# Routing of a top-4-of-32 expert layer, done tile by tile inside the output projection

**Profiler page.** The page is one execution under the profiler, slowest core; times in us unless marked ns, Lnnn a source line. Parts: engine busy times, 40 slices in busy tenths (PEclk is TensorE's granted clock), DMA queues, the critical chain, the costliest instruction groups (busy, mean ns, idle before and its releaser), DMA issues. The chain is left out here.

```text
span 2782.0 us, 35412 instructions
## 1 busy us (share of the span) xinstructions
PE 2311.3 (83%) x13331; PEld 2013.5 (72%) x13331; DVE 1810.8 (65%) x1721; ACT 1358.0 (49%) x1283; POOL 337.9 (12%) x224
## 2 busy tenths in 40 slices
PE   6989888678679786578844999999999999999962
PEld 6989778668667675578733787777777778777750
DVE  2217455458663343536445888889889888888848
ACT  2115454263252352123213676777777777777731
POOL 0000102016000000000222011101111111111104
PEclk8889998889877897789956999999999999999985
DMA  3213225661416434174125899999999999999953
GB/s 110 68 45 101 69 73 157 205 186 51 137 45 201 133 111 145 65 235 127 69 108 197 328 372 360 373 368 369 370 375 369 380 360 368 369 369 367 368 217 128
DMA packets 292410, 615.25 MB, mean 221 GB/s; under 512 B 25924, under 2 KB 186096, under 8 KB 258716
## 3 DMA queue, kind: packets, MB, share of 16 engines
q1 hardware_dynamic: 258988, 554.68, 55.4%
q0 software_dynamic: 12112, 34.30, 3.2%
q10 hardware_dynamic: 21216, 24.95, 2.6%
HBM read 549.86 MB, written 66.64 MB: 222 GB/s over the span
## 5 line engine op out<-in xcount | busy, mean ns | idle before, releaser
L2535 DVE TENSOR_TENSOR ew_lo<-ew_raw,ew_hi 128x2048 fp32r<-128x2048 f32 x384 | 874.8, 2288 | 146.0 <-ACT ew_hi L2584 144.9
L2584 ACT CAST ew_hi<-ew_raw 128x2048 fp32r<-128x2048 f32 x384 | 732.9, 1916 | 292.2 <-PE bank L2487 224.5
L363 PE MATMUL bank<-x_hi,p_hi 128*128 128x256 f32 (+1 forms) x1184 | 369.0, 312 | 85.2 <-DVE p_lo L341 61.8
L363 PE MATMUL bank<-x_lo,p_hi 128*128 128x256 f32 (+1 forms) x1184 | 355.8, 300 | 0.0
L363 PE MATMUL bank<-x_hi,p_lo 128*128 128x256 f32 (+1 forms) x1184 | 354.2, 299 | 0.0
L363 PEld LDWEIGHTS bank<-x_hi,p_hi 128*128 128x128 f32 x1184 | 246.9, 209 | 107.4 <-issue 74.6
L2487 PE MATMUL bank<-ew_hi,ex_hi 128*128 128x512 f32 x1024 | 279.5, 395 | 0.4 <-DVE ex_lo L2540 0.4
L2487 PE MATMUL bank<-ew_hi,ex_lo 128*128 128x512 f32 x1024 | 275.5, 391 | 0.0
L2487 PE MATMUL bank<-ew_lo,ex_hi 128*128 128x512 f32 x1024 | 275.0, 391 | 0.0
L363 PEld LDWEIGHTS bank<-x_lo,p_hi 128*128 128x128 f32 x1184 | 246.7, 208 | 1.6 <-issue 1.6
L363 PEld LDWEIGHTS bank<-x_hi,p_lo 128*128 128x128 f32 x1184 | 245.1, 207 | 0.0
(11 more groups left out here) (485 smaller groups left out, 3913.2 us busy)
## 6 DMA issues: line engine op xcount, KB each, us to landing
ew_raw<-in_moe_w SPq DMA_DIRECT2D x384, 1024.0 KB, 7.0
p_raw<-in_w_in SPq DMA_DIRECT2D x74, 512.0 KB
columns<-p_out ACTq DMA_DIRECT2D x74, 260.0 KB, 2.1
pa_w_raw<-in_w_in SPq DMA_DIRECT2D x10, 1024.0 KB
combine_arena<-choice_out SPq DMA_DIRECT2D x4, 2048.0 KB, 13.5
mg_gate<-columns SPq DMA_DIRECT2D x24, 260.0 KB, 4.4
cs_kv<-in_cache_kv_w SPq DMA_DIRECT2D x3, 2048.0 KB, 14.0
rows<-p_rows ACTq DMA_DIRECT2D x20, 256.0 KB, 2.4
```

What stands on the lines that cost most here:

```text
L363: last = pe.matmul(out[:, 0:b - a], w[:, i % 3, k, :], x[:, k, a:b], start=(k == 0 and j == 0), stop=(k == KT - 1 and j == 2))
L2535: dve.tensor_tensor(m.w_lo[:, p % RING, :], m.raw[:, p % RAW, :], m.w_hi[:, p % RING, :].bitcast(F32), ALU.subtract).then_inc(s_lo, 1)
L2584: act.copy(m.w_hi[:, p % RING, :], m.raw[:, p % RAW, :]).then_inc(s_hi, 1)
```

**Old kernel.**

| What | Value |
|---|---|
| Measured time, median of 3 | 2788.06 us (2787.62 to 2790.49) |
| The profiled execution's own time | 2783.66 us |
| Its span | 2782.0 us |
| PE busy | 2311.3 us (83%) |
| DVE busy | 1810.8 us (65%) |
| ACT busy | 1358.0 us (49%) |
| One 128x2048 subtraction in the experts, L2535, DVE | 2288 ns, x384 |
| Granted TensorE clock, mean | 0.895 |
| Moved from 1540 to 1700 us | 370 GB/s, DMA share 0.95 |
| PE busy from 1540 to 1700 us | 158.24 of 160 us |
| PE busy from 1412 to 1480 us | 23.58 of 68 us, clock 0.50 |

**Reference program.**

```python
merged = ga * (ya @ w_branch_a) + gb * (yb @ w_branch_b) + gc * (yc @ w_branch_c)
x = layernorm(ALPHA * x + merged @ w_out, ln1_g, ln1_b)
logits = x @ router_w + router_b
top_v, top_e = lax.top_k(logits, 4)
gates = softmax(top_v)
# each token goes to its 4 experts:
u = x @ w1[e] + b1[e]
glu, lin = minimum(u[..., ::2], 7), clip(u[..., 1::2], -7, 7)
y += gate * ((glu * sigmoid(1.702 * glu) * (lin + 1)) @ w2[e] + b2[e])
out = layernorm(ALPHA * x + y, ln2_g, ln2_b)
```

**Change tried.** The stage `route` is gone. Its work stands in `project_out`: for tile c, from tile 2 on, the logits of tile c-2 go ahead of the first half of tile c on TensorE and its ranks go between the two halves; choices, places and shares of tile c-2 are on VectorE, the exponentials on ScalarE and the scatters on GpSimd. Tiles 3 and 4 are routed behind the last half. The split of the experts' bias rows moves into `merge`, into memory that `xT` takes later. The first six weight loads move to the start of `experts`.

```diff
 def merge(...):
+            sp.dma_start(b1r, t["moe_b1"][0]).then_inc(s_b1, 16)
...
+                if n == KT + 3:                       # ScalarE
+                    act.wait_ge(s_b1, 16)
+                    act.copy(b1h, b1r).then_inc(s_b1h, 1)
...
+                if n == KT + 5:                       # VectorE
+                    dve.wait_ge(s_b1h, 1)
+                    dve.tensor_tensor(b1l, b1r, b1h.bitcast(F32), ALU.subtract).then_inc(s_b1l, 1)
...
 def project_out(nc, m, t):                            # TensorE
+            def logits(c):
+                a, R = TILES[c]
+                pe.wait_ge(s_e2, c + 1)
+                for k in range(KT):
+                    last = pe.matmul(m.bank[0:R, 0, 0:32], m.xT[:, k, a:a + R], rw[:, k, :], start=(k == 0), stop=(k == KT - 1))
+                last.then_inc(s_lg, 1)
+            def ranks(c):
+                R = TILES[c][1]
+                pe.wait_ge(s_m, c + 2)
+                if c >= 1:
+                    pe.wait_ge(s_d, c)
+                for b in range(c):
+                    pe.matmul(m.bank[0:R, 1, 0:32], m.ones[:, 0:R], mask[:, b, :], start=(b == 0), stop=False)
+                pe.matmul(m.bank[0:R, 1, 0:32], stri[0:R, 0:R], mask[0:R, c, :], start=(c == 0), stop=True).then_inc(s_rk, 1)
             for c, (a, R) in enumerate(TILES):
                 if c >= 2:
                     pe.wait_ge(s_x, 2 * (c - 1))
+                if c == 2:
+                    pe.wait_ge(s_rt, 64)
+                if c >= 2:
+                    logits(c - 2)
+                half(c, 0)
+                if c >= 2:
+                    ranks(c - 2)
+                half(c, 1)
                 if c >= 1:
+                    turned(c - 1)
+            logits(NT - 2)
+            ranks(NT - 2)
+            turned(NT - 1)
+            logits(NT - 1)
+            ranks(NT - 1)
...
+            for c, (a, R) in enumerate(TILES):        # VectorE
+                x = xr[0:R, c, :]
+                if c >= 2:
+                    choices(c - 2)
+                for h in range(2):
+                    dve.wait_ge(s_mm, 2 * c + h + 1)
+                    xh = x[:, h * 512:(h + 1) * 512]
+                    dve.scalar_tensor_tensor(xh, xh, ALPHA, m.bank[0:R, 2 + 2 * (c % 2) + h, :], ALU.mult, ALU.add).then_inc(s_x, 1)
+                    if h == 0 and c >= 2:
+                        places(c - 2)
+                        shares(c - 2)
+                dve.wait_ge(s_x, 2 * c + 2)
+                norm.statistics(dve, c)
+                norm.factors(dve, c)
+            for c in range(NT - 2, NT):
+                choices(c)
+                places(c)
+            for c in range(NT - 2, NT):
+                shares(c)
...
             for c in range(NT):                       # ScalarE
+                if c >= 2:
+                    powers(c - 2)
                 norm.root(act, c)
                 norm.scale(act, c)
                 if c >= 1:
+                    rest(c - 1)
...
             for c in range(NT):                       # GpSimd
+                if c >= 2:
+                    scatter(c - 2)
                 norm.finish(pool, c)
+            scatter(NT - 2)
+            scatter(NT - 1)
...
 def experts(...):
+            for k in range(RAW):
+                sp.dma_start(tile_memory(m, k, False), up_tile(t, 0, k)).then_inc(s_w[k], 16)
+                if k == 0:
+                    bias_rows(sp, 0)
```

More of the change, by code:

```diff
@@ L137, in norm_memory @@
         self.norm = self.sb(ctx, "norm", [128, (T // 128 + 1) * D + 2 * D + 64])
+        self.route = self.sb(ctx, "route", [128, 1464])
         self.wo_hi, self.wo_lo = (self.sb(ctx, n, [128, 2, KT, 512], R32) for n in ("wo_hi", "wo_lo"))
@@ L141, in route_memory @@
     def route_memory(self, ctx):
-        self.route = self.sb(ctx, "route", [128, 2108])
         self.raw = self.sb(ctx, "ew_raw", [128, RAW, 2048])
@@ L1936, with merge @@
 ITEMS = PASSES * NE
-def merge(nc, m, t, y_d, pj):
+def merge(nc, m, t, y_d, pj, b1d):
     with ExitStack() as ctx:
@@ L1966, in operands @@
             return src[:, :, cols], hi[:, :, cols], lo[:, :, cols]
+        s_b1, s_b1h, s_b1l, s_b1s = (st.sem(n) for n in ("b1", "b1h", "b1l", "b1s"))
+        spare = m.xT[0:NE].rearrange("p k q -> p (k q)")
+        b1r, b1h, b1l = spare[:, 0:2 * FF], spare[:, 2 * FF:4 * FF].bitcast(R32), spare[:, 0:2 * FF].bitcast(R32)
         block = ctx.enter_context(nc.Block())
@@ L1994, in _ @@
             sp.wait_ge(s_wo, 32)
+            sp.wait_ge(s_b1l, 1)
+            sp.dma_start(b1d[:, 0, :], b1h.bitcast(F32)).then_inc(s_b1s, 16)
+            sp.dma_start(b1d[:, 1, :], b1l.bitcast(F32)).then_inc(s_b1s, 16)
+            sp.wait_ge(s_b1s, 32)
         @block.tensor
@@ L2063, in project_out @@
     x1d = nc.dram_tensor("x1_rows", [T, D], F32).ap()
+    table = nc.dram_tensor("slot_table", [(ITEMS + 2) * SLOTS_E, 2], U32).ap()
     wo = [m.wo_raw[:, i] for i in range(2)]
+    w = m.work
+    gates = w[:, 0:20].rearrange("p (c k) -> p c k", c=NT)
+    dest = w[:, 20:40].bitcast(U32).rearrange("p (c k) -> p c k", c=NT)
+    counts = w[:, 40:43].bitcast(mybir.dt.int32)
+    GT = m.GT
     with ExitStack() as ctx:
@@ L2070, in project_out @@
         s_ld, s_mm, s_x, s_out, s_t2, s_e2, s_hi, s_lo = (st.sem(n) for n in ("ld", "mm", "x", "out", "t2", "e2", "hi", "lo"))
+        s = m.route
+        rw = s[:, 0:256].rearrange("p (k n) -> p k n", k=KT)
+        rb, iota = s[:, 256:288], s[:, 288:320]
+        tok = s[:, 320:360].bitcast(U32).rearrange("p (c k i) -> p c k i", c=NT, k=TOPK)
+        stri = s[:, 500:628]
+        lg = s[:, 640:800].rearrange("p (c e) -> p c e", c=NT)
+        v8 = s[:, 800:840].rearrange("p (c e) -> p c e", c=NT)
+        i8 = s[:, 840:880].bitcast(U32).rearrange("p (c e) -> p c e", c=NT)
+        if8 = s[:, 880:920].rearrange("p (c e) -> p c e", c=NT)
+        mask = s[:, 1000:1160].rearrange("p (c e) -> p c e", c=NT)
+        G = s[:, 1160:1320].rearrange("p (c e) -> p c e", c=NT)
+        oh = w[:, 64:704].rearrange("p (c k e) -> p c k e", c=NT, k=TOPK)
+        pr = s[:, 1320:1448].rearrange("p (k e) -> p k e", k=TOPK)
+        rank = s[:, 1448:1452]
+        df = s[:, 1452:1456]
+        gs = s[:, 1456:1457]
+        cm = s[:, 1457:1460]
+        ge = s[:, 1460:1464]
+        s_rt, s_lg, s_v, s_e, s_ee, s_m, s_rk, s_cnt, s_g, s_gt, s_d, s_sc = (st.sem(n) for n in (
+            "rt", "lg", "v", "e", "ee", "m", "rk", "cnt", "g", "gt", "d", "sc"))
         start = [("m", 0, 0), ("w", 0, 0), ("w", 0, 1), ("w", 1, 0), ("w", 1, 1)] + [("m", c, 0) for c in range(1, NT)]
@@ L2084, in project_out @@
         block = ctx.enter_context(nc.Block())
[L2086 to L2098, removed]
         @block.sync
@@ L2105, in _ @@
             sp.dma_start(lnb, t["ln1_b"][0].partition_broadcast(128)).then_inc(s_ld, 16)
+            sp.dma_start(rw, t["router_w"][0].rearrange("(k p) n -> p k n", p=128)).then_inc(s_rt, 16)
+            sp.dma_start(rb, t["router_b"][0].partition_broadcast(128)).then_inc(s_rt, 16)
+            sp.dma_start(iota, t["c_iota"][0].partition_broadcast(128)).then_inc(s_rt, 16)
+            sp.dma_start(s[:, 320:360].bitcast(U32), t["c_token"]).then_inc(s_rt, 16)
             for c, (a, R) in enumerate(TILES):
@@ L2112, in _, with turned, half @@
         def _(pe):
+            def turned(c):
+                R = TILES[c][1]
+                pe.wait_ge(s_n, c + 1)
+                if c >= 1:
+                    pe.wait_ge(s_e2, c)
+                for k in range(KT):
+                    last = pe.transpose(m.bank[:, 6 + k // 4, (k % 4) * 128:(k % 4) * 128 + R], xr[0:R, c, k * 128:(k + 1) * 128], m.ident[0:R, 0:R])
+                last.then_inc(s_t2, 1)
+            def logits(c):
+                a, R = TILES[c]
+                pe.wait_ge(s_e2, c + 1)
+                for k in range(KT):
+                    last = pe.matmul(m.bank[0:R, 0, 0:32], m.xT[:, k, a:a + R], rw[:, k, :], start=(k == 0), stop=(k == KT - 1))
+                last.then_inc(s_lg, 1)
+            def ranks(c):
+                R = TILES[c][1]
+                pe.wait_ge(s_m, c + 2)
+                if c >= 1:
+                    pe.wait_ge(s_d, c)
+                for b in range(c):
+                    pe.matmul(m.bank[0:R, 1, 0:32], m.ones[:, 0:R], mask[:, b, :], start=(b == 0), stop=False)
+                pe.matmul(m.bank[0:R, 1, 0:32], stri[0:R, 0:R], mask[0:R, c, :], start=(c == 0), stop=True).then_inc(s_rk, 1)
+            def half(c, h):
+                a, R = TILES[c]
+                for k in range(KT):
+                    if k % 4 == 0:
+                        pe.wait_ge(s_lo, max(order[("m", c, 0)], order[("w", h, k // 4)]))
+                    for j, (x, w) in enumerate(((m.mg_hi, m.wo_hi), (m.mg_hi, m.wo_lo), (m.mg_lo, m.wo_hi))):
+                        last = pe.matmul(m.bank[0:R, 2 + 2 * (c % 2) + h, :], x[:, k, a:a + R], w[:, h, k, :],
```

(204 more changed lines are left out.)

**Forecast.** The prediction took the kernel as bound by TensorE in the output projection and by one serial chain in the routing. Its terms: 2788.1 - 49.7 + 20.4 + 4.5 + 5.5 + 2.3 = 2771 us, range 2761 to 2784.

**Outcome.** Run time stayed within half a per cent, down by 0.26%.

The changed kernel takes 2781.94 us (median of 19 runs) against 2790.49 us for the kernel before in the same sessions. The ratio is 0.9974 with a 95% interval of 0.9963 to 0.9984: by the ratio 7.3 us faster (4.5 to 10.3); the two medians are 8.6 us apart. One of the 19 runs of the kernel before took 11635.92 us, and the median is not moved by it. The forecast was 17 us faster. The direction was right, and by the ratio the size was less than half of what was forecast.

What follows compares the result with a forecast made beforehand.

Steps and rivals of the forecast that it cites:

- What leaves the path: Between last projection sum and experts' start: 80.2 us shrinks to 30.5 us, only tiles 3 and 4 left, 49.7 us off.
- The waits: Projection: TensorE idles about 4.4 us for ScalarE's copy, three times; with logits and ranks 20.4 us added.
- one fall of the clock in three pauses: Projection: after TensorE pauses of 4.4 us the clock drops once in three, adding 4.5 us in all.
- The experts' start: Start of the experts: first six loads no longer hidden, first rows' split behind tile 3, up work 5.5 us later.
- The merge: Merge: the bias subtraction joins its VectorE-bound part, adding 2.3 us.
- give-back: Experts: loads stay behind, one part of the strongest slower case, together some 25 us more, 2796 us; slower had chance 0.06.

**Why the prediction was right in direction and wrong in size.**

**The main cause.** The change takes 49.8 us of routing off the path between the last sum of the projection and the start of the experts, and puts 31.5 us into the projection, 6.7 us into the start of the experts and 3.3 us into the merge. That leaves 8.0 us in the traces; the medians (2790.49 and 2781.94 us) are 8.6 us apart and the ratio says 7.3 us. Most of what was added is three TensorE pauses with the lower clock behind them, 24.7 us. The logits of tile c-2 stand ahead of tile c and wait 4.6 us, three times, for ScalarE's copy of the turned rows, which stands behind the scaling of tile c-1. With the logits moved between the two halves of the tile, ranks, choices and places moved back with them and nothing left out, the pauses were gone, the projection took 57.2 us in place of 81.9, and the kernel took 2760.57 us, ratio to before 0.9876.

**What leaves the path: right.** The forecast had 30.5 us from the last sum to the start of the experts, with only tiles 3 and 4 still to be routed. It was 30.4 us, in place of 80.2. Of the 30.5 us only 13.6 were named one by one (the copy, one tile's logits, four scatters); the other 16.9 us stood as one lump with no row behind it, so an agreement to 0.1 us is partly luck.

**The waits: right.** The forecast had about 4.4 us of idle TensorE per tile from the order of the ScalarE stream. The trace has 4.61, 4.60 and 4.60 us. Together with the work of the logits and ranks this term was forecast at 20.4 us; with the clock kept up by matmuls in the pauses the projection grew from 50.4 to 71.1 us, by 20.7.

**The step that failed: one fall of the clock in three pauses, 4.5 us in all.** It was sized by one row of the kernel before, where a pause of 5.49 us was followed by the lower level, and for the slightly shorter pauses one fall in three was allowed. In the kernel after, the clock fell in all three. The logits then took 3.59 us in place of 1.97, and projection matmuls 0.63 us in place of 0.39 for several us more. With the same pauses filled with 20 thrown-away matmuls each, the clock stayed up and the projection took 10.8 us less. So this term was 10.8 us and not 4.5. That is 3.6 us for each of three falls: it was their number that was taken too low, and not the price of one, for which the forecast had 4.5 us. The Trainium skill, page "TensorE: Matmul & The Clock Gate", section "HAM oscillation — how this bites in real kernels", describes a loop in which the wait ahead of each group of matmuls lets the clock fall, so that every group starts at the lower level. The trace agrees, three times in three.

**The experts' start: size nearly right, but another wait ended last.** It took 6.7 us more. The forecast had 5.5 us, with the split of the first gathered rows held up behind the fourth weight tile. The weights were not what it waited for in the end: in the kernel after the fourth tile's low part was begun at 1478.90 us and ended at 1481.19 us, and the gathered rows only reached TensorE at 1481.62 us. They were close, though. An estimate from these rows: with the rows there in time, their own low part (1.23 us) would have ended near 1482.5 us, 18.5 us behind the start of the stage in place of 22.0, so some 3.3 of the 6.7 us would have been there by the weights alone. What the forecast left at nothing was the table read, 6.45 us in place of 2.25, and the gather behind it, 9.2 us in place of 6.7, as both now run beside 6 MB of weights. Moving only those loads in the kernel before gave a start of 22.4 us (15.3 before) and 4.7 us (0.3 to 9.2) on the time. The Trainium skill, page "DMA: Bandwidth & Descriptors", section "Issuing engines are not separate DMA queues", says that transfers run on the same DMA engines and interleave whichever engine issued them; the trace agrees, as GpSimd's small read went slower beside SyncE's stream.

**The merge: 3.3 us for a forecast of 2.3, most of it ahead of the term that was forecast.** The forecast was the subtraction of the bias rows on VectorE, and it took its 2.27 us there. But the four traces with the bias rows in the merge take 143.6 to 144.1 us for it, the two without 140.5 and 141.2, and 2.1 to 2.9 us of it are there at the fifth weight split, long ahead of the subtraction. In those four the load of the bias rows is issued ahead of the fifth weight tile and holds SyncE for 5.2 to 5.3 us (6.7 us in one of them). That the load is the cause was read from the order of the rows and not tried by itself.

**The sum.** Against the forecast of -17.0 us the traces miss 6.6 us in the projection, 1.2 us at the experts and 1.0 us in the merge; the rest is 0.2 us. Behind the start of the experts no run shows that gain was given back, though the traces cannot settle it. From the first up matmul to the end the one trace before took 1287.1 us, and the five with the weight loads at the start of the experts 1291.7 to 1299.5 us; but the execution traced before was 6.8 us shorter than the median of its kernel. Against a give-back speaks that these loads, moved alone in the kernel before, cost 6.9 us between the medians, where the start of the experts had grown by 7.1 us.

**What to carry to other kernels.**

When work is woven into a busy engine's stream, put each piece where its input has surely been made: the same logits half a tile later, with the ranks behind them, made the projection 24.7 us shorter. A pause of a few us on TensorE is priced twice, as waiting and as matmuls at the lower clock behind it; here 13.8 and 10.8 us for three. A prefetch that loses the stage it was hidden in also slows the small transfers that stand at the head of the next one.

**What the runs showed of the hardware that was not expected.**

- Three pauses of 4.6 us (5.6 us with the eight transposes at their head) let the granted clock fall each time, and the matmuls stayed at the lower level for 6 to 9 us from the end of the pause. 20 matmuls in place of each pause kept it at 1.00. Behind the last sum shorter pauses were followed by the lower level too: the logits of tile 3 took 3.62 us after a pause of 4.43 us in the kernel after, and 3.62 us after one of 3.49 us in the kernel with its logits between the halves.
- GpSimd waited 6.2 to 6.5 us for a table read of 0.5 KB beside the stream of 1 MB loads, in all five traces that had it, and 2.25 us on quiet queues.
- Two executions of one program differed by 7.8 us over the 1290 us of the experts and the end and by 4.6 us over the 1190 us up to the last mixer, while 82 us of projection repeated within 0.1 us.
